# Differential attention: large and small query blocks in turn, the root a round later, products four steps behind

### What is the reference?

```python
def block(i):                                   # 16 blocks of 128 queries, for each head
    mask = chunk_mask(s0, seq)                  # key chunk <= query chunk
    a1 = masked_softmax(q1 @ k1 * scale, mask)
    a2 = masked_softmax(q2 @ k2 * scale, mask)
    return (a1 - lam * a2) @ v                  # v: 128 columns
od = rmsnorm(od, diff_subln) * (1 - lam_init)   # over the 128 columns of a head
out_a = od @ w_o_diff
merged = sigmoid(ga + b0) * out_a + sigmoid(gb + b1) * out_b   # out_b: the other branch
```

### What does the change do?

The query blocks of a head come in the order 15, 0, 14, 1, ... 8, 7, so that each group of four has 34 units. A block's place in its group (`slot_of`) is chosen so that the group is two runs of two neighbouring blocks, and its transposing DMA becomes two of half the size. The root of a group is asked for one round after the sum instead of in the same round, and the scaling one round later than before. The value products run four steps behind the scores instead of three. `pe_c` takes the token blocks of its first part in the order 0, 3, 1, 2, as the groups are ready.

```diff
@@ -347,14 +347,21 @@
                 out += [(h, qt, i == 0, i == len(tiles) - 1, tl) for i, tl in enumerate(tiles)]
             return out
 
+        QBS = [x for i in range(8) for x in (NT - 1 - i, i)]
+
+        def slot_of(qb):
+
+            j = min(qb, NT - 1 - qb) // 2
+            return qb - 2 * j if qb < 8 else 2 + qb - (NT - 2 - 2 * j)
+
         def steps_d(h):
-            units = [(qb, kt) for qb in range(NT) for kt in [qb] + list(range(qb))]
+            units = [(qb, kt) for qb in QBS for kt in [qb] + list(range(qb))]
             return [(h, units[i:i + 4]) for i in range(0, len(units), 4)]
 
         STM = [x for h in range(8) for x in steps_m(h)]
         STD = [x for h in range(8) for x in steps_d(h)]
         PER_SEQ = len(STM) + len(STD)
-        LAG = 3
+        LAG, LAG_D = 3, 4
 
         def last_of_block(qb, kt):
             return kt == max(qb - 1, 0)
@@ -379,7 +386,7 @@
                     if last_of_block(qb, kt) or u == 3:
                         n += 1
                     if last_of_block(qb, kt):
-                        of_block[h * NT + qb] = n
+                        of_block[h * NT + QBS.index(qb)] = n
                 of_step.append(n)
             return of_step, of_block, n
 
@@ -411,22 +418,25 @@
 
             n = len(STD)
             halves = {4 + 4 * q: (q // 2, q % 2) for q in range(2 * NT)}
-            sums, odns = {}, {}
+            sums, roots, odns = {}, {}, {}
             rounds = []
-            for i in range(n + LAG + 6):
-                met = i - LAG if LAG <= i < n + LAG else None
+            for i in range(n + LAG_D + 6):
+                met = i - LAG_D if LAG_D <= i < n + LAG_D else None
                 ended = []
                 if met is not None:
                     h, units = STD[met]
-                    ended = [h * NT + qb for qb, kt in units if last_of_block(qb, kt)]
+                    ended = [h * NT + QBS.index(qb) for qb, kt in units if last_of_block(qb, kt)]
                 for b in ended:
                     if b % 4 == 3:
                         sums[i + 1] = b // 4
-                        odns[i + 3] = b // 4
+                        roots[i + 2] = b // 4
+                        odns[i + 4] = b // 4
                 mask = i - 1 if 1 <= i <= n and masked_d(STD[i - 1]) else None
-                rounds.append((i if i < n else None, met, ended, halves.get(i), mask, sums.get(i), odns.get(i)))
+                rounds.append((i if i < n else None, met, ended, halves.get(i), mask, sums.get(i), roots.get(i),
+                               odns.get(i)))
             return rounds
 
+        TBS = [(0, 3, 1, 2)] + [(0, 1, 2, 3)] * 7
         ORDM = order_m()
         ORDD = order_d()
 
@@ -444,7 +454,7 @@
 
         def turned_d(e, s, g):
 
-            e.wait_ge(d_od[g % 2], 16 * (16 * s + g // 2 + 1))
+            e.wait_ge(d_od[g % 2], 32 * (16 * s + g // 2 + 1))
 
         def kq_last(s, h):
 
@@ -694,7 +704,7 @@
                         wait_tile(("sc", k0 + k))
                     p = pt[k % 10]
                     for u, (qb, kt) in enumerate(units):
-                        n = h * NT + qb
+                        n = h * NT + QBS.index(qb)
                         a = 4 + n % 3
                         if kt == qb:
                             use(("acc", s, "d", n), a, counted=False)
@@ -705,7 +715,7 @@
                         if last_of_block(qb, kt) or u == 3:
                             ins.then_inc(a_av, 1)
 
-                for begun, met, _, piece_, _, _, _ in ORDD:
+                for begun, met, _, piece_, _, _, _, _ in ORDD:
                     if begun is not None and begun >= LAG:
                         score_d(s, begun)
                     if met is not None:
@@ -718,20 +728,19 @@
                 for j in range(8):
                     wga, wgb, wod, wom = w_c(s, j)
                     wait_w(("c", s, j))
-                    for tb in range(NB):
+                    for tb in TBS[j]:
                         cs = slice(tb * 512, (tb + 1) * 512)
                         for n, (wx, src, nk) in enumerate(((wga, hT, 8), (wgb, hT, 8), (wod, odT, 8), (wom, omT, 4))):
-                            if n == 2 and j == 0:
-                                turned_d(e, s, 28 + tb)
-                                if tb == 0:
-                                    turned_d(e, s, 27)
+                            if n == 2 and j == 0 and tb < 2:
+                                turned_d(e, s, 28 + 2 * tb)
+                                turned_d(e, s, 29 + 2 * tb)
                             if n == 3 and j == 0:
                                 turned_m(e, s, 7, tb)
                             b = RING[k % 7]
                             k += 1
                             use(("c", s, j, tb, n), b)
                             group(bk(b), [(wx[:, c, :], src[:, c, cs]) for c in range(nk)], full[b])
-                    w_last[("c", s, j)] = B.at[("c", s, j, 3, 3)][:2]
+                    w_last[("c", s, j)] = B.at[("c", s, j, TBS[j][3], 3)][:2]
 
             def pe_d(s):
                 wo = [parts(("wo", s, nh), (8, 512))[0] for nh in range(2)]
@@ -936,8 +945,8 @@
 
             def act_c(s):
                 for j in range(8):
-                    for tb in range(NB):
-                        K = s * 32 + j * 4 + tb
+                    for i, tb in enumerate(TBS[j]):
+                        K = s * 32 + j * 4 + i
                         if K >= 2:
                             e.wait_ge(c_mg, K - 1)
                         for n in range(2):
@@ -1183,14 +1192,14 @@
             def dve_diff(s):
 
                 def block(n):
-                    g, i = n // 4, n % 4
+                    g, i = n // 4, slot_of(QBS[n % NT])
                     a = 4 + n % 3
                     rc = rcs[:, 2 * i:2 * i + 2]
                     e.wait_ge(a_av, s * AV_PER_SEQ + BLOCK_AV[n])
                     chain(e.reciprocal(out=rc, in_=accd(a)[:, :, 128]))
                     chain(e.tensor_scalar(out=om2[:], in0=accd(a)[:, 1, 0:128], scalar1=rc[:, 1:2], scalar2=neglam,
                                           op0=ALU.mult, op1=ALU.mult))
-                    if i == 0:
+                    if n % 4 == 0:
                         e.wait_ge(f_out, s * 32 + max(g - 1, 0))
                     e.scalar_tensor_tensor(out=odf[g % 2][:, i, :], in0=accd(a)[:, 0, 0:128], scalar=rc[:, 0:1],
                                            in1=om2[:], op0=ALU.mult, op1=ALU.add).then_inc(back[a], 1)
@@ -1215,7 +1224,7 @@
                                                      op1=ALU.mult)
                     ins.then_inc(f_out, 1)
 
-                for _, _, ended, piece_, _, sum_, odn_ in ORDD:
+                for _, _, ended, piece_, _, sum_, _, odn_ in ORDD:
                     if odn_ is not None:
                         block_out(odn_)
                     if sum_ is not None:
@@ -1493,17 +1502,17 @@
                     b, n, _ = B.at[kq_last(s, j)]
                     e.wait_ge(full[b], n)
                     load_c(j)
-                for _, _, _, _, mask, sum_, _ in ORDD:
+                for _, _, _, _, mask, _, root, _ in ORDD:
                     if mask is not None:
                         gone(("sc", s * PER_SEQ + len(STM) + mask))
                         v = pt[mask % 10][:].rearrange("p (m b c) -> p m b c", m=2, c=128)
                         for u in masked_d(STD[mask]):
                             e.memset(v[64:128, :, u, 0:64], 0.0).then_inc(z_md, 1)
                         e.wait_ge(z_md, s * NMASK_D[-1] + NMASK_D[mask])
-                    if sum_ is not None:
-                        block_rstd(s, sum_)
-                        e.wait_ge(f_rs, s * 32 + sum_ + 1)
-                        if sum_ == 18:
+                    if root is not None:
+                        block_rstd(s, root)
+                        e.wait_ge(f_rs, s * 32 + root + 1)
+                        if root == 18:
                             load_c(2)
                 for j in range(3, 8):
                     load_c(j)
@@ -1616,9 +1625,11 @@
 
             def turn_d(s, g):
                 e.wait_ge(f_out, s * 32 + g + 1)
-                qs = slice((g % 4) * 512, (g % 4) * 512 + 512)
-                e.dma_start_transpose(out=odT[:, g // 4, qs].rearrange("p (i q) -> p i q", i=4),
-                                      in_=odn[g % 2][:].rearrange("p i d -> p (i d)")).then_inc(d_od[g % 2], 16)
+                j = g % 4
+                for i, q0 in enumerate((256 * j, 256 * (7 - j))):
+                    e.dma_start_transpose(out=odT[:, g // 4, q0:q0 + 256].rearrange("p (i q) -> p i q", i=2),
+                                          in_=odn[g % 2][:, 2 * i:2 * i + 2, :].rearrange("p i d -> p (i d)")
+                                          ).then_inc(d_od[g % 2], 16)
 
             def load_consts():
                 e.dma_start(out=vecs[:], in_=vecs_d).then_inc(d_const, 16)
@@ -1670,7 +1681,7 @@
```

(2 more changed lines are left out.)

### What does the profiler show before the change?

The page is one execution under the profiler, slowest core; times in us unless marked ns, Lnnn a source line. Parts: engine busy times, 40 slices in busy tenths (PEclk is TensorE's granted clock), DMA queues, the critical chain, the costliest instruction groups (busy, mean ns, idle before and its releaser), DMA issues.

```text
span 3029.8 us, 63797 instructions; the slowest of 8 cores (3012.7 to 3029.8 us)
## 1 busy us (share of the span) xinstructions
PE 2804.2 (93%) x22962; PEld 1629.0 (54%) x23248; DVE 1368.1 (45%) x2878; ACT 1255.1 (41%) x1705; POOL 576.8 (19%) x1010
## 2 busy tenths in 40 slices
PE   5899988889999999999978998888899999999998
PEld 3345556665444448448443555566654444584583
DVE  4755356565336221222776553565643362212237
ACT  4266567885223110220462656777842231102114
POOL 4600021221102110111365001112111021001113
PEclk9999999999999999999998999998899999999999
DMA  8342441312434875686654234313123357846952
GB/s 180 77 98 60 76 54 42 44 40 43 37 41 114 104 93 67 89 103 89 161 148 105 77 73 67 45 42 54 29 42 37 45 135 88 103 62 86 118 83 112
DMA packets 348643, 239.66 MB, mean 79 GB/s; under 512 B 151602, under 2 KB 321714, under 8 KB 348340
## 3 DMA queue, kind: packets, MB, share of 16 engines
q0 software_dynamic: 230240, 113.00, 30.8%
q1 hardware_dynamic: 118100, 122.57, 15.8%
HBM read 290.84 MB, written 33.55 MB: 107 GB/s over the span
## 4 chain that ended last, share of the span: by engine, by line
PE 78%; DVE 8%; issue 5%; DMA 3%; ACT 2%; POOL 2%; SPq 1%; DVEq 0%; ACTq 0%; POOLq 0%
PE ps L482 59%; PE ps L703 7%; PE ps L678 4%; PE ps L630 3%; PE ps L652 2%; ACT pt L928 1%; DVE om L1191 1%; PE ps L547 1%; DVE osq L1204 1%; PE ps L604 1%; POOL fstat L1378 1%; DVE odn L1213 1%; PE ps L526 1%; DMA xsA<-x 1%; DMA omT<-omn 1%
## 5 line engine op out<-in xcount | busy, mean ns | idle before, releaser
L482 PE MATMUL ps<-h2T,wslot 128*128 128x512 bf16 x2756 | 606.3, 379 | 3.2
L935 ACT ACTIVATE pt<-ps 128x1024 bf16<-128x1024 f32 x544 | 516.8, 1044 | 153.3 <-PE ps L678 152.0
L482 PEld LDWEIGHTS ps<-h2T,wslot 128*128 128x128 bf16 x2816 | 275.0, 98 | 329.0
L703 PE MATMUL ps<-V,pt 128*128 128x129 bf16 x4352 | 366.5, 229 | 77.6 <-POOL pt L1501 44.4
L482 PE MATMUL ps<-hT,wslot 128*128 128x512 bf16 x1744 | 406.4, 379 | 2.6
L975 ACT ACTIVATE sg<-ps 128x512 f32<-128x512 f32 x176 | 105.1, 597 | 634.9 <-PE ps L482 634.9
L928 ACT ACTIVATE pt<-ps 128x1024 bf16<-128x1024 f32 (+1 forms) x320 | 271.2, 894 | 183.2 <-PE ps L630 139.0
L703 PEld LDWEIGHTS ps<-V,pt 128*128 128x128 bf16 x4352 | 264.8, 101 | 145.0 <-issue 97.3
L1268 DVE TENSOR_TENSOR hid<-ps,sg 128x512 bf16<-128x512 f32 x176 | 121.6, 691 | 416.4 <-PE ps L482 416.4
L482 PE MATMUL ps<-wslot,hid 128*128 128x256 bf16 x2816 | 308.1, 273 | 0.0
L482 PEld LDWEIGHTS ps<-wslot,hid 128*128 128x128 bf16 x2816 | 275.6, 98 | 32.7
(11 more groups left out here) (146 smaller groups left out, 3290.9 us busy)
## 6 DMA issues: line engine op xcount, KB each, us to landing
wslot<-w_ffn_gate POOLq DMA_DIRECT2D x44, 512.0 KB, 8.1
wslot<-w_ffn_up POOLq DMA_DIRECT2D x44, 512.0 KB, 10.8
wslot<-w_ffn_down POOLq DMA_DIRECT2D x16, 1408.0 KB, 13.4
xsA<-x SPq DMA_DIRECT2D x32, 512.0 KB, 11.8
xsD<-x SPq DMA_DIRECT2D x32, 512.0 KB, 3.9
y<-ys SPq DMA_DIRECT2D x32, 512.0 KB, 2.6
scr<-stg SPq DMA_DIRECT2D x24, 512.0 KB, 3.0
rtab<-rope_tabs SPq DMA_DIRECT2D x32, 256.0 KB, 5.3
```

Source lines behind the costliest of these rows:

```text
L482: ins = e.matmul(out, lhsT=lh, rhs=rh, start=i == 0, stop=i == n - 1)
L703: ins = e.matmul(accd(a)[:, m, :], lhsT=p[:, c0:c0 + 128], rhs=Vd[h // 4][:, kt, h % 4, 0:129], start=kt == qb and m == 0, stop=True, skip ...
L935: e.activation(out=p[:], in_=pair(r), func=AF.Exp, scale=SC_D).then_inc(back[r], 1)
```

### What were the times without the change?

| | |
|---|---|
| runs | 3032.56, 3035.5, 3397.01 us |
| median | 3035.5 us |
| profiled execution | 3032.42 us, span of its slowest core 3029.8 us |
| TensorE (PE) | busy 2804.2 us, 93% of the span |
| VectorE (DVE) | busy 1368.1 us, 45% |
| ScalarE (ACT) | busy 1255.1 us, 41% |
| GpSimd (POOL) | busy 576.8 us, 19% |
| granted TensorE clock, mean, by core | 0.972 to 0.981 |
| first and last value product of the two differential stages | start at 389.1 us and 2225.9 us |

### Did it help?

Run time went down by 2.9%.

The kernel after the change takes 2946.01 us (median of four runs, 2938.32 to 2947.77), beside 3032.56 us for the kernel before (median of three): ratio 0.9709, 95% interval 0.9685 to 0.9732, so 86.6 us or 2.9% less. Executions in which one die ran slower at a lower clock are left out of every time here; with the one such run counted in, the median of the kernel before is 3034.03 us.

A forecast was written before the change was run, and what follows sets the result against it. ScalarE was taken to bound the stage at 567 us against some 665 us, so at most about 98 us could go; 80 us was taken for idle time and clock: 3035.5 - 80 = 2955.5, predicted 2956 us, range 2936 to 2986.

The forecast's parts named there:

- both waits would go: TensorE ahead of value products: nearly all of 77.6 us idle goes, 44.4 for the memset and 32.6 for an accumulator.
- both come from short blocks in a row: At the start of a head, short blocks' memsets queue on GpSimd behind the root; each block needs VectorE's whole chain.
- no masked step would come closely behind one: With large and small blocks in turn, 34 units a group, no masked step closely follows a root on GpSimd.
- The fourth step as slack of about 0.9 us: Value products another round behind the scores: the fourth round of lag adds about 0.9 us of slack.
- The clock: TensorE: clock 0.83 in a stretch with 7.5 us of 40 idle; a step's scores took 0.61 instead of 0.40 us.
- Its 80 us: Gain taken for the differential attention stage, idle time and clock together.
- its ceiling of 98 us: Most the stage can lose: from some 665 us now to ScalarE's 567 us, about 98 us.
- ScalarE as the limit of the undisturbed loop: Differential attention loop: undisturbed, ScalarE's exps bound it, ten in 9.38 us, 0.94 us each.
- a floor estimated at 567 us: Shortest stage: 544 exps at 0.94 us are 511 us, plus 56 us for 64 half projections of V.
- The way to the other side: VectorE, busy 24.7 us of 40, becomes the limit; only about half the idle time goes, ending near 2995 us.

### Why was the prediction right, and where it was not?

**The main cause.** The kernel became 86.6 us faster (3032.6 to 2946.0 us) because two waits of TensorE ahead of the value products of the differential attention went from 77.0 us to 7.5 us, one for an accumulator that VectorE had not emptied (32.6 to 0.8 us), one for a memset of GpSimd (44.4 to 6.7 us), and because TensorE, with fewer and shorter gaps, spent less time at low clock. Each wait needs its own part of the change. With the new block order alone the accumulator wait was gone, the memset wait rose to 97.2 us, and the kernel took 3045.3 us, no gain over 3032.6 us. With the late root and the fourth step of lag alone the memset wait fell to 5.6 us, the accumulator wait was 44.0 us, and it took 2992.2 us. Together: 2946.0 us. The order is worth 46 us once the memset is no longer in the way, and nothing before.

**That both waits would go: right.** The forecast took 77.6 us of idle time ahead of value products and said that nearly all of it would go; 15.8 us is left, 8.0 us of which is of a kind that the trace names only "issue". Ahead of score products it rose from 2.9 to 9.9 us, so that 54.8 us went in all.

**That both come from short blocks in a row: wrong for the memset.** This holds for the accumulator. For the memset the forecast did name the root and its wait for the sum, but took the short blocks to be what brings memsets behind it. What decides is when the root is asked for: GpSimd works in order, the root waits for VectorE's sum (3.59 us in a case of the kernel before, 4.00 us in one with the new order alone) and then takes 1.0 us, and a memset behind it is late. In rising order, short blocks and all, the late root and the fourth step left 2 such waits where there had been 32. Putting large and small blocks in turn without them made it worse: 61 waits. It brings a masked step close behind nearly every root; the forecast's statement that no masked step would come closely behind one failed in nearly every group, and the waits went only with the later root and the fourth step.

**The fourth step as slack of about 0.9 us: right in kind, small in effect.** With three steps of lag in the changed kernel the memset wait was 28.4 us, but the time only 6 us longer (2952.4 us, two runs). Asking for the root in its old round, with four steps, cost 21 us (2967.5 us). By the mean of the cores' stages the two are 13.2 and 29.0 us, so the sizes depend on the core that is read, and their order does not. The later root was the larger part, and the forecast gave it no price of its own.

**The clock: right that it gives time back; the total is partly luck.** Idle time before score and value products fell by 54.8 us (80.5 to 25.7 us), and the same products were busy 22.6 us less (593.7 to 571.1 us). Those add up to 77.4 us of the 85.5 us by which the stages shortened; over all eight cores it is 59.6 and 25.5 us of 90.4 us. Busy times of groups overlap, so such sums are rough. The forecast had no term for the half projections of V, which on the six cores with all their records were busy 3.6 us less on average. Its 80 us was not added up from terms but was a discount from its ceiling of 98 us: less idle time went than it expected, the clock had no size of its own, and the two together came out near it. It also read the clock, 0.83, from the stretch with the weight transfers, a gap that the change left in place; most other stretches before were granted 0.91 to 1.00. The price of gaps was measured: with four weight transfers of each sequence taken out from ahead of a memset, two gaps with 6.3 us of waiting went and the stages shortened by 11.7 us, by 10.3 us on average over the cores. The granted clock in such a stretch was 0.87 instead of 1.00, and eight value products took 1.05 us at the lower level (1.2 GHz) and 0.63 us at the higher (2.4 GHz). The Trainium skill, "TensorE: Matmul & The Clock Gate", Part 1, says that the clock has these two levels only and is set from how busy TensorE has lately been; the trace agrees, in that the slow rounds come right behind the gap and pass as work goes on.

**ScalarE as the limit of the undisturbed loop: right for heads 4 to 7 only.** With half of the exp left out, rounds there fell from 0.92 to 0.89 us, with each exp waiting 0.29 us for its scores, and the stages by 10.4 us, inside the 8 to 15 us expected if ScalarE is the limit (8.1 us by the mean of the cores). In heads 0 to 3, where TensorE also makes V, ScalarE is not the limit: 40 us held 37 exps with the whole exp and with half of it, and TensorE was busy 39.85 and 40.00 us of them. The forecast's ceiling, that at most 98 us can go to a floor estimated at 567 us, held on the slowest core: the stages ended at 586.2 us, and at 574.5 us with the weights moved. With the weights moved five of the eight cores ended below the floor, down to 564.8 us, so it was estimated slightly too high. The Trainium skill, "ScalarE: Activation LUTs", section "What ACT_TABLE_LOAD costs", gives 186 ns and 0.833 ns a column for such an instruction, less about 93 ns when they follow each other, so an estimate of 0.95 us for 1024 columns; the trace has 14 in 13.02 us, 0.93 us each, and agrees.

**The way to the other side: did not happen.** VectorE was to become the limit once rounds close up. It was busy up to 29.90 us of 40 and the accumulator wait was 0.8 us. It does become one, but only if blocks end close together: in rising order, with the memset out of the way, the accumulator wait grew from 32.6 to 44.0 us.

### What carries over to other kernels?

When an engine that works in order serves a fast loop and now and then does a chore that waits for another engine, put the chore where its input is surely ready, behind the urgent work of that round; a round of delay was worth 21 us here. Before changing an order for one wait, list what else follows from it on every in-order engine: the order that removed 32.6 us of one wait added 52.8 us to another. And measure the parts together as well as alone, as here one part was worth 0 us without the others and 46 us with them.

### What was not expected of the hardware?

- Idle time in many small pieces cost little extra here. With three steps of lag in the changed kernel TensorE was idle ahead of score and value products for 36.7 us on average over the eight cores, and these were busy 564.6 us; in the changed kernel itself it was idle for 21.9 us and they were busy 566.9 us, no less for 14.8 us less idle time. The changed kernel's memset waits are 3 with 6.7 us in sum (up to 3.6 us), the other's are 27 with 28.4 us (up to 3.4 us). That the size of the pieces is the reason is not shown: with four steps and the early root the waits are alike, 29 with 34.3 us, and the products were busy 569.5 us. These are single executions.
- Issuing one of the weight transfers in this stage holds GpSimd for 0.79 to 0.97 us; four in a row, 3.5 us, were enough to leave TensorE waiting 2.75 us in one sequence and 3.6 us in the other. The Trainium skill, "GPSIMD Engine Reference", section 4, says that for transfers issued through this engine its own cores write the descriptors; the trace agrees, in that no memset ran in that time.
